# Reordering the opening of a two-block transformer kernel: modulation slabs ahead of the tokens, and their products on four column quarters of TensorE

### What is the reference?

```python
def modulate(h, shift, scale):
    return h * (1 + scale) + shift

cond_lat = jax.nn.silu(c)[:, None, :]
cond_ctx = jax.nn.silu(c_ctx)[None, None, :]
for i in range(DEPTH):
    m_lat = jnp.split(cond_lat @ ada_w[i] + ada_b[i], 6, axis=-1)
    m_ctx = jnp.split(cond_ctx @ ada_w[i] + ada_b[i], 6, axis=-1)
    a_lat = modulate(h_lat, m_lat[0], m_lat[1])
    a_ctx = modulate(h_ctx, m_ctx[0], m_ctx[1])
    ...
```

### What was edited?

The slabs of `ada_w[0]` are now issued by SyncE directly after the identity table: four, then the tokens, then four more with the first retention slab at place 6 among them, then the cos/sin table and two further retention slabs. The rows of small vectors and the broadcasts are issued by ScalarE's queue. TensorE starts on the slabs when the first group of vectors is turned and silu is taken; the other groups are turned after the second slab, the tokens after the fifth. Each slab's eight matmuls take a 128 x 32 stationary (two used columns, the rest zero) and go round the four column quarters of the array, two matmuls accumulating in each quarter's 32 PSUM partitions. VectorE copies all 128 partitions; a matmul with a 128 x 2 selector (`ada_pick`) sums the four partial rows and turns them to columns. Two splits of retention slabs move from the opening to behind the modulation of the tokens (ScalarE two, VectorE one), and the ring's release rule follows the new order.

```diff
+    slabs.insert(FIRST, slabs.pop(RAW_ONLY))
...
+FIRST = 6
+ADA_AT = [0, 1, 2, 3, 4, 5, 7, 8]
+
+
+def split_at(n):
+    return RAW_ONLY + n if n else FIRST
+
+
+def split_of(s):
+    return s - RAW_ONLY if s != FIRST else 0
...
-    if s >= RING + RAW_ONLY:
-        k.sy.wait_ge(k.used.h, s - RING - RAW_ONLY + 1)
+    if s - RING in ADA_AT:
+        k.sy.wait_ge(k.lo.h, s - RING + 1)
     elif s >= RING:
-        k.sy.wait_ge(k.lo.h, s - RING + 1)
+        k.sy.wait_ge(k.used.h, split_of(s - RING) + 1)
...
 def sp_setup(k):
     a, sy = k.a, k.sy
-    sy.dma_start(k.table0[:, :], a["table0"]).then_inc(*k.vectors.up(16))
-    sy.dma_start(k.ret_dec[:, :], a["ret_decay"].rearrange("d h -> (d h)").partition_broadcast(P)).then_inc(*k.vectors.up(16))
-    sy.dma_start(k.alog[:, :, :].rearrange("p l h -> p (l h)"),
-                 a["a_log_2"].rearrange("l h -> (l h)").partition_broadcast(P)).then_inc(*k.vectors.up(16))
-    sy.dma_start(k.dtb[:, :, :].rearrange("p l h -> p (l h)"),
-                 a["dt_bias_2"].rearrange("l h -> (l h)").partition_broadcast(P)).then_inc(*k.vectors.up(16))
+    sy.dma_start(k.table0[:, :], a["table0"]).then_inc(*k.table2.up(16))
+    for _ in range(4):
+        sp_slab(k)
+    for half, src in enumerate((a["x"], a["ctx"])):
+        sy.dma_start(k.tok[:, half, :, :], src[0].rearrange("(a p) n -> p a n", p=P)).then_inc(*k.tokens.up(16))
+    for _ in range(5):
+        sp_slab(k)
+    sy.dma_start(k.t1tab[:, :], a["table1"]).then_inc(*k.table1.up(16))
+    for _ in range(2):
+        sp_slab(k)
+    for _ in range(2):
+        sp_side(k)
+    sp_slab(k)
+
+
+def act_loads(k):
+    a, s = k.a, k.s
     for g, srcs in enumerate(k.groups):
         r0 = 0
         for x in srcs:
-            sy.dma_start(k.rows[r0:r0 + x.shape[0], g, :], x).then_inc(*k.vectors.up(16))
+            landed = k.vectors if g else k.table2
+            s.dma_start(k.rows[r0:r0 + x.shape[0], g, :], x).then_inc(*landed.up(16))
             r0 += x.shape[0]
-    for half, src in enumerate((a["x"], a["ctx"])):
-        sy.dma_start(k.tok[:, half, :, :], src[0].rearrange("(a p) n -> p a n", p=P)).then_inc(*k.tokens.up(16))
-    sy.dma_start(k.t1tab[:, :], a["table1"]).then_inc(*k.table1.up(16))
-    for _ in range(RING - 1):
-        sp_slab(k)
-    for _ in range(RAW_ONLY):
-        sp_slab(k)
-    for _ in range(2):
-        sp_side(k)
+    s.dma_start(k.ret_dec[:, :], a["ret_decay"].rearrange("d h -> (d h)").partition_broadcast(P)).then_inc(*k.vectors.up(16))
+    s.dma_start(k.alog[:, :, :].rearrange("p l h -> p (l h)"),
+                a["a_log_2"].rearrange("l h -> (l h)").partition_broadcast(P)).then_inc(*k.vectors.up(16))
+    s.dma_start(k.dtb[:, :, :].rearrange("p l h -> p (l h)"),
+                a["dt_bias_2"].rearrange("l h -> (l h)").partition_broadcast(P)).then_inc(*k.vectors.up(16))
 
 
...
+    g.memset(k.ada_in[:, :, :], 0.0).then_inc(*k.pool.up())
...
+    k.s.wait_ge(*k.pool.at(1))
+    k.s.activation(k.ada_in[:, :, 0:2], k.par[:, 0, 0:2 * KD].rearrange("p (v i) -> p i v", v=2), ACT.Silu).then_inc(
+        *k.act.up())
     k.s.wait_ge(*k.vectors.now())
     k.s.activation(k.decay[:, 0:2 * RET_H], k.ret_dec[:, :], ACT.Exp).then_inc(*k.act.up())
     act_hi(k)
-    act_hi(k)
-    act_hi(k)
+
...
 def dve_setup(k):
-    for g, srcs in enumerate(k.groups):
-        r0 = sum(x.shape[0] for x in srcs)
-        k.v.wait_ge(*k.group_turned.at(g + 1))
-        k.v.tensor_copy(k.par[:, g, 0:r0], k.AB[g % 4][:, 0:r0]).then_inc(*k.par_ready.up())
-    for n in range(8):
-        half, tt, q = n // 4, n // 2 % 2, n % 2
-        k.v.wait_ge(*k.token_turned.at(n + 1))
-        k.v.tensor_copy(k.hb[:, half, 4 * q:4 * q + 4, tt * P:(tt + 1) * P],
-                        k.AB[2 * tt + q][:, :].rearrange("p (k t) -> p k t", k=4)).then_inc(*k.tokens_done.up())
-    k.v.wait_ge(*k.act.at(2))
-    k.v.tensor_scalar(k.decay[:, 2 * RET_H:4 * RET_H], k.decay[:, 0:2 * RET_H], -1.0, None, ALU.mult).then_inc(*k.dve.up())
-    for n in range(RAW_ONLY):
-        k.v.wait_ge(*k.ada_sum.at(n + 1))
-        k.v.tensor_copy(k.row[:, n * T:(n + 1) * T], k.GB[n % 2][0][0:2, 0:T]).then_inc(*k.lo.up())
-    dve_lo(k)
-    dve_lo(k)
-    k.v.wait_ge(*k.ada_turned.at(1))
+    v = k.v
+    dve_group(k, 0)
+    v.wait_ge(*k.table2.now())
+    v.tensor_reduce(k.ada_pick[:, :], k.ident.rearrange("p (j c) -> p c j", j=4)[:, 0:2, :], axis=AX.X, op=ALU.add).then_inc(
+        *k.dve.up())
+    for n, at in enumerate(ADA_AT):
+        if at == FIRST + 1:
+            dve_lo(k)
+        v.wait_ge(*k.ada_sum.at(n + 1))
+        v.wait_ge(*k.ada_turned.at(n - 1))
+        v.tensor_copy(k.ada_rows[:, n % 2, :], k.GB[n % 2][0][:, 0:T]).then_inc(*k.lo.up())
+        if n == 1:
+            for g in range(1, len(k.groups)):
+                dve_group(k, g)
+            v.wait_ge(*k.act.at(3))
+            v.tensor_scalar(k.decay[:, 2 * RET_H:4 * RET_H], k.decay[:, 0:2 * RET_H], -1.0, None, ALU.mult).then_inc(
+                *k.dve.up())
+        if n == 4:
+            for i in range(8):
+                half, tt, q = i // 4, i // 2 % 2, i % 2
+                v.wait_ge(*k.token_turned.at(i + 1))
+                v.tensor_copy(k.hb[:, half, 4 * q:4 * q + 4, tt * P:(tt + 1) * P],
+                              k.AB[2 * tt + q][:, :].rearrange("p (k t) -> p k t", k=4)).then_inc(*k.tokens_done.up())
+    v.wait_ge(*k.ada_turned.at(RAW_ONLY))
     m = k.mods1[:, 0, 0:2 * KD, :]
-    k.v.tensor_tensor(m, k.AB[0][:, 0:4 * KD].rearrange("p (n v) -> p n v", v=2),
-                      k.par[:, 1, 0:2 * KD].unsqueeze(2).broadcast_to([P, 2 * KD, 2]), ALU.add).then_inc(*k.dve.up())
-    k.v.wait_ge(*k.dve.now())
+    v.tensor_tensor(m, k.GB[0][1][:, 0:4 * KD].rearrange("p (n v) -> p n v", v=2),
+                    k.par[:, 1, 0:2 * KD].unsqueeze(2).broadcast_to([P, 2 * KD, 2]), ALU.add).then_inc(*k.dve.up())
+    v.wait_ge(*k.dve.now())
     m = k.mods1[:, 0, KD:2 * KD, :]
-    k.v.tensor_scalar(m, m, 1.0, None, ALU.add).then_inc(*k.mods_ready.up())
-
-
-def pe_setup(k):
+    v.tensor_scalar(m, m, 1.0, None, ALU.add).then_inc(*k.mods_ready.up())
+
+
...
+def pe_ada_turn(k, n):
+    k.te.wait_ge(k.lo.h, ADA_AT[n] + 1)
+    for c in range(2):
+        at = 4 * n + 2 * c
+        m = k.te.matmul(k.GB[0][1][:, at:at + 2], k.ada_rows[:, n % 2, c * P:(c + 1) * P], k.ada_pick[:, :], start=True,
+                        stop=True)
+    m.then_inc(*k.ada_turned.up())
+
+
+def pe_setup(k):
+    te = k.te
+    te.wait_ge(*k.table2.now())
+    pe_group(k, 0)
+    te.wait_ge(*k.act.at(2))
+    for n, at in enumerate(ADA_AT):
+        ws = k.raw[at % RING][:, :].rearrange("p (k c) -> p k c", k=KD)
+        te.wait_ge(*k.at_slot[at])
         if n >= 2:
-            te.wait_ge(k.lo.h, n - 1)
+            te.wait_ge(k.lo.h, ADA_AT[n - 2] + 1)
         for i in range(KD):
-            m = te.matmul(k.GB[n % 2][0][0:2, 0:T], k.cact[:, i:i + KD + 1:KD], ws[:, i, :], start=i == 0,
-                          stop=i == KD - 1)
+            m = te.matmul(k.GB[n % 2][0][QUARTERS[i % 4], 0:T], k.ada_in[:, i, :], ws[:, i, :], start=i < 4, stop=i >= 4)
         m.then_inc(*k.ada_sum.up())
-    te.wait_ge(k.lo.h, RAW_ONLY)
-    te.wait_ge(*k.tokens_done.at(8))
-    for n in range(2 * KD):
-        m = te.transpose(k.AB[0][:, 2 * n:2 * n + 2], k.row[:, n * P:(n + 1) * P], k.ident[0:2, 0:2])
-    m.then_inc(*k.ada_turned.up())
+        if n:
+            pe_ada_turn(k, n - 1)
+        if n == 1:
+            te.wait_ge(*k.vectors.now())
+            for g in range(1, len(k.groups)):
+                pe_group(k, g)
+        if n == 4:
+            pe_tokens(k)
+    pe_ada_turn(k, RAW_ONLY - 1)
 
 
...
+    act_hi(k)
+    act_hi(k)
 
 
...
+    dve_lo(k)
...
-    k.row = m.take("modulation_rows", [2, 2 * D])
+    k.ada_in = m.take("ada_in", [P, KD, P // 4])
+    k.ada_rows = m.take("ada_rows", [P, 2, T])
+    k.ada_pick = m.take("ada_pick", [P, 2])
```

More of the change, by code:

```diff
@@ L459, in act_hi @@
 def act_hi(k):
-    s = RAW_ONLY + k.n["act"]
+    i = k.n["act"]
+    s = split_at(i)
     if s >= len(k.slabs):
@@ L465, in act_hi @@
     k.s.wait_ge(*k.at_slot[s])
-    k.s.wait_ge(k.used.h, max(s - RAW_ONLY - HIGHS + 1, 0))
-    k.s.activation(k.w_hi[s % HIGHS][:, 0:n], k.raw[s % RING][:, 0:n], ACT.Copy).then_inc(*k.hi.up())
+    k.s.wait_ge(k.used.h, max(i - HIGHS + 1, 0))
+    k.s.activation(k.w_hi[i % HIGHS][:, 0:n], k.raw[s % RING][:, 0:n], ACT.Copy).then_inc(*k.hi.up())
 def dve_lo(k):
-    s = RAW_ONLY + k.n["dve"]
+    i = k.n["dve"]
+    s = split_at(i)
     if s >= len(k.slabs):
@@ L475, in dve_lo @@
     n = slab_size(k, s)
-    k.v.wait_ge(k.hi.h, s - RAW_ONLY + 1)
-    k.v.tensor_tensor(k.w_lo[s % RING][:, 0:n], k.raw[s % RING][:, 0:n], k.w_hi[s % HIGHS][:, 0:n].bitcast(F32),
+    k.v.wait_ge(k.hi.h, i + 1)
+    k.v.tensor_tensor(k.w_lo[s % RING][:, 0:n], k.raw[s % RING][:, 0:n], k.w_hi[i % HIGHS][:, 0:n].bitcast(F32),
                       ALU.subtract).then_inc(*k.lo.up())
 def pe_slab(k):
```

(38 more changed lines are left out.)

### What does the profiler show before the change?

One profiled execution on the slowest core, in us unless ns is written; L12 is line 12 of the kernel. 1 busy time (PEld: TensorE's weight loads), 2 busy tenths in 40 slices (PEclk: granted clock), 3 DMA queues, 4 the chain that ended last, 5 costly groups with the idle time before them and its releaser, 6 DMA issues.

```text
span 2985.8 us, 61177 instructions
## 1 busy us (share of the span) xinstructions
PE 2828.6 (95%) x26596; PEld 2675.9 (90%) x26596; DVE 2008.2 (67%) x2887; ACT 1226.4 (41%) x1633; POOL 336.9 (11%) x331
## 2 busy tenths in 40 slices
PE   7999998999999998998999989999999998999999
PEld 4888886999999877988999988999999998988998
DVE  4787686777776797677646765676565577647654
ACT  2222324444444334434544422455454444144643
POOL 5000001202001121004010020020020101000301
PEclk9999998999999998999998999999999999999999
DMA  7454353899996786998655622456576663233664
GB/s 272 124 173 156 117 166 114 224 256 279 257 270 194 209 246 184 265 289 218 183 162 153 165 62 86 114 169 179 166 194 168 172 169 101 87 105 114 178 166 131
DMA packets 747400, 525.15 MB, mean 176 GB/s; under 512 B 19370, under 2 KB 711788, under 8 KB 747004
## 3 DMA queue, kind: packets, MB, share of 16 engines
q1 hardware_dynamic: 743004, 516.18, 60.4%
q0 software_dynamic: 4128, 5.06, 0.6%
HBM read 520.07 MB, written 2.94 MB: 175 GB/s over the span
## 4 chain that ended last, share of the span: by engine, by line
PE 40%; DVE 9%; ACT 6%; issue 5%; DMA 1%; POOL 0%; DVEq 0%; SPq 0%; ACTq 0%; POOLq 0%
PE bank L497 11%; PE bank L499 11%; PE bank L498 11%; ACT weights_hi L467 4%; DVE weights_lo L477 2%; DVE conv_out L2304 1%; PE bank L2478 1%; PE bank L2470 1%; PE bank L2482 1%; PE bank L1453 1%; PE bank L526 1%; DMA weights_raw<-in_ffn_w 1%; DVE side_sums_odd L598 0%; DVE side_sums L598 0%; PE bank L1445 0%
## 5 line engine op out<-in xcount | busy, mean ns | idle before, releaser
L477 DVE TENSOR_TENSOR weights_lo<-weights_raw,weights_hi 128x2048 fp32r<-128x2048 f32 (+3 forms) x414 | 853.9, 2063 | 367.5 <-ACT weights_hi L467 367.2
L467 ACT ACTIVATE weights_hi<-weights_raw 128x2048 fp32r<-128x2048 f32 (+3 forms) x414 | 709.3, 1714 | 628.5 <-PE bank L499 498.9
L497 PE MATMUL bank<-ffn_in_hi,weights_hi 128*128 128x256 f32 x1184 | 343.9, 290 | 20.1 <-DVE ffn_in_lo L1223 10.5
L498 PE MATMUL bank<-ffn_in_lo,weights_hi 128*128 128x256 f32 x1184 | 338.9, 286 | 0.0
L499 PE MATMUL bank<-ffn_in_hi,weights_lo 128*128 128x256 f32 x1184 | 338.5, 286 | 0.0
L497 PE MATMUL bank<-mix_in_hi,weights_hi 128*128 128x256 f32 x960 | 284.2, 296 | 6.8 <-DVE mix_in_lo L1988 3.7
L497 PE MATMUL bank<-mac_in_hi,weights_hi 128*128 128x256 f32 x1024 | 288.7, 282 | 1.6 <-DVE mac_prod L2087 1.1
L499 PE MATMUL bank<-mac_in_hi,weights_lo 128*128 128x256 f32 x1024 | 289.8, 283 | 0.0
L498 PE MATMUL bank<-mac_in_lo,weights_hi 128*128 128x256 f32 x1024 | 289.4, 283 | 0.0
L498 PE MATMUL bank<-mix_in_lo,weights_hi 128*128 128x256 f32 x960 | 276.5, 288 | 0.0
L499 PE MATMUL bank<-mix_in_hi,weights_lo 128*128 128x256 f32 x960 | 276.1, 288 | 0.0
(11 more groups left out here) (434 smaller groups left out, 7017.7 us busy)
## 6 DMA issues: line engine op xcount, KB each, us to landing
weights_raw<-in_ffn_w SPq DMA_DIRECT2D x132, 512.0 KB, 6.4
weights_raw<-in_w_in SPq DMA_DIRECT2D x120, 512.0 KB, 5.1
side_weights<-in_ada_w SPq DMA_DIRECT2D x86, 576.0 KB, 4.4
weights_raw<-in_ffn_wg SPq DMA_DIRECT2D x88, 512.0 KB, 4.0
weights_raw<-in_ffn_wu SPq DMA_DIRECT2D x88, 512.0 KB, 5.3
weights_raw<-in_ffn_wd SPq DMA_DIRECT2D x64, 704.0 KB, 4.6
weights_raw<-in_ffn_w SPq DMA_DIRECT2D x48, 704.0 KB, 7.3
side_weights<-in_ada_w SPq DMA_DIRECT2D x112, 256.0 KB, 3.1
```

Of the source, the lines that this page charges most:

```text
L467: k.s.activation(k.w_hi[s % HIGHS][:, 0:n], k.raw[s % RING][:, 0:n], ACT.Copy).then_inc(*k.hi.up())
L477: k.v.tensor_tensor(k.w_lo[s % RING][:, 0:n], k.raw[s % RING][:, 0:n], k.w_hi[s % HIGHS][:, 0:n].bitcast(F32), ALU.subtract).then_inc(*k.l ...
L497: k.te.matmul(out, l[0], r[0], start=first, stop=False)
L498: k.te.matmul(out, l[0], r[1], start=False, stop=False)
```

### How fast was the old version?

| what | value |
|---|---|
| time, median of 3 | 2984.95 us (2981.44 to 2986.52) |
| profiled execution: time, span | 2987.08 us, 2985.8 us |
| busy share: PE, DVE, ACT, POOL | 95%, 67%, 41%, 11% |
| mean granted TensorE clock | 0.97 |
| DMA over the span, and from 0 to 60 us | 176 GB/s; 323 GB/s, 19.40 MB |
| loads from 0 to 60 us: one weight slab; tokens; table | 1024 KB; 2 x 1024 KB; 544 KB |
| loads from 0 to 60 us: bias expansion | 64 x 28 KB |
| chain of waits, share of the span: PE, DVE, ACT, issue, DMA | 40%, 9%, 6%, 5%, 1% |

### What was predicted before the run?

DMA was taken to bound the opening: 3 us start, 34 us of loads and 3 us of finish put modulation at about 40 us, 15 us earlier; less 1.5 us given back, net 13.5 us, giving 2971.5 us, range 2965 to 2980.

### What happened to the run time?

The kernel needs nearly the same time, 0.48% less.

The changed kernel took 2970.97 us (median of 4, 2966.42 to 2974.61) beside 2984.05 us of the kernel before on the same chip: ratio 0.9952, 95% interval [0.9937, 0.9967]. That is 13.1 us, or by the interval 10 to 19 us. The profiled execution took 2972.39 us.

A forecast was written before the change was run, and what follows sets the result against it.

The forecast's parts named there:

- the opening's gain comes off the end: Whole kernel: TensorE has no gap behind the opening (50.00 of 50 us busy), so time lost there should come off the end.
- DMA sets the opening, with the last slab at 37 us: Opening: 12.9 MB up to the last modulation slab take 34 us at 379 GB/s, from a start at 3 us.
- the quarters overlap, 0.9 us a slab: Slab products on TensorE: a quarter of 3.47 us, some 0.9 us a slab, hidden under DMA's 2.8 us.
- the 3 us of the forecast: End of the opening: last product, copy, selector and sum take 3 us, so modulation is final at about 40 us.
- the moved splits are a cost of 1.5 us: Behind the modulation: the second retention slab's low part, 2.30 us, now runs there and gives back perhaps 1.5 us.
- the net is 13.5 us: Whole kernel: modulation 15 us earlier, less perhaps 1.5 us given back, nets 13.5 us, for 2971.5 us.
- the gain up to the modulation: Opening: modulation final at about 40 us in place of 55.14 us, 15 us earlier.
- The strongest counter-case: Opening: quarters don't overlap, 3.47 us a slab, modulation at about 49 us, 2985 us; chances within 0.2% 0.11, slower 0.03.
- The loss of 6 us feared in late splits and side loads: Within the no-gain case: late splits and side loads held behind a retention slab cost 6 us or more.

### Why the time came out near the forecast, and which steps missed

**The main cause.** The kernel is 13.1 us faster because layer 0's modulation is final at 43.65 us in place of 55.14 us and the first projection starts at 45.89 us in place of 57.91 us. The last modulation slab was multiplied from 39.49 us, where TensorE's eight slab products had ended at 49.7 us, and the sum of the bias no longer stands behind two long operations of VectorE. No part of the change that was tried alone does this, and the quarter products, the move of the small rows to ScalarE's queue and the moved splits are each needed for the whole. From 10 us on three things ran side by side in the kernel before and ended within 8 us of each other: TensorE's products (to 49.7 us), the landing of the slabs (the first retention slab at 47.16 us), and VectorE's low parts of retention slabs ahead of the bias sum (to 54.8 us). All had to move. With the slab products on one quarter again the first projection is 7.7 us later (53.61 us), with the small rows on SyncE's queue again 9.4 us (55.31 us), with the splits put back 6.1 us (51.97 us); the quarter products alone in the old kernel move it by nothing (58.13 us; time ratio 0.9995).

One part stays unproven: that the slabs stand ahead of the tokens. Two kernels with the quarter products and the moved splits, and with the small rows still ahead of the first slab on SyncE's queue, differ in this order and in the order of TensorE's turns that follows it. With the old order the modulation was final at 52.20 us, with the new one at 53.08 us (time ratios 0.9988 and 0.9986). So the gain of the loads came only when the rows left SyncE's queue; the old order with moved rows was not run.

**That the opening's gain comes off the end** was forecast from a TensorE without gaps behind it, and holds: the lead is 12.0 us at the first projection, 11.9 us at the retention output near 150 us, 12.3 us at the first FFN near 510 us. Over the kernel before, the changed one and six variants the time follows the start of the first projection, within the scatter of the runs.

**That DMA sets the opening, with the last slab at 37 us** (12.9 MB at 379 GB/s, from 3 us on) was right in kind. TensorE waited for slabs three times, 7.5 us in all. The term was too small by 2.5 us: the last slab was multiplied from 39.49 us. Up to 39.4 us the queues of SyncE, Pool and ScalarE had moved 12.28 + 0.88 + 0.32 = 13.5 MB, not 12.9 MB, which at 379 GB/s is 1.6 us more. The nine slabs, the tokens and the identity are only 11.7 of SyncE's 12.28 MB; the other 0.6 MB belongs to loads issued behind the last modulation slab. And DMA dipped to 258 GB/s from 12 to 16 us, (379 - 258) x 4 us = 0.48 MB or about 1.3 us. These two add up to 2.9 us, by an estimate from the windows.

Why DMA dipped stays open. A full ring of weight slots is not the reason: with all eight matmuls of a slab in one quarter the first slot came free at 17.02 + 0.41 = 17.43 us in place of 12.68 + 0.42 = 13.10 us, and DMA moved 272 GB/s from 12 to 16 us and 405 GB/s from 16 to 24 us, much as after the change (258 and 403 GB/s). With the small rows on SyncE's queue there was no such dip: 357 GB/s from 13 to 24 us, 386 GB/s from 20 to 30 us.

**That the quarters overlap, 0.9 us a slab** was right in kind at full clock: 1.07 us from the first start to the last end, against 3.64 us on one quarter, 3.4 times as fast where four times was forecast. It missed the clock. TensorE now waited for slabs, and its clock fell: it was busy 1.07 us of the 6 us from 20 to 26 us, at a granted clock of 0.50, and at 0.50 again from 39 to 44 us, which is 1.2 GHz. In the kernel before, busy with the slower products, it had 1.00 from 22 to 50 us. The last slab and its selectors ran at that clock, and the stretch from there to the final modulation took 4.16 us, not the 3 us of the forecast. With the bias expansion held until the modulation was final, the same stretch found the clock at 1.00 and took 2.66 us. The Trainium skill, "TensorE: Matmul & The Clock Gate", Part 1, states that the throttled clock is the default and activity releases it; the traces agree. So part of the cheaper product is given back: 1.93 us in place of 1.07 us for the last slab. Of the overlap the Trainium skill, "TensorE: Matmul & The Clock Gate", Part 3, has 2.38 times for three column tiles and 3.07 times for four row tiles; the 3.4 times here, for four column tiles of 256 float32 columns, is of that kind.

**That the moved splits are a cost of 1.5 us** is the step that failed. They cost nothing that the trace shows: the lead did not shrink behind the first projection. They are a gain of 6.1 us at the first projection: with the splits put back it started at 51.97 in place of 45.89 us. Of this 5.3 us come from VectorE, where in program order a low part that waits for a late slab stood ahead of the bias sum (modulation final at 48.98 in place of 43.65 us); the other 0.8 us came behind the modulation, where ScalarE first finished another high part. It could be read in the kernel before, here its timeline from 50 to 55 us:

```profile
50.10 2.27 DVE L477 TENSOR_TENSOR weights_lo<-weights_raw,weights_hi 128x2048 fp32r<-128x2048 f32 x1
50.23 1.15 PE L771 MATMUL bank<-ident_ones,modulation_rows 2*128 2x2 f32 x16 [0.51 <-DVE modulation_rows L728]
...
52.54 2.29 DVE L477 TENSOR_TENSOR weights_lo<-weights_raw,weights_hi 128x2048 fp32r<-128x2048 f32 x1 [0.17 <-ACT weights_hi L467]
...
54.75 0.18 DVE L733 TENSOR_TENSOR modulation<-bank,vectors 128x32 f32<-128x32 f32 x1
```

TensorE's last turn ended at 50.23 + 1.15 = 51.38 us, but the sum came at 54.75 us, behind the low parts at 50.10 and 52.54 us. The forecast took modulation from the rows of TensorE and DMA alone and never asked what stood before the sum on the engine that made it.

**That the net is 13.5 us** was in part luck, nearer than its terms: the gain up to the modulation was forecast as 15 us and was 11.5 us, the cost behind it as 1.5 us and was none, and the two misses partly cancel. The measured 13.1 us has an interval of 10 to 19 us, so it can't tell 13.5 from 12.0 us; the traces show 12.0 us as the part that belongs to the opening, and what the measured time has beyond it stays open.

**The strongest counter-case**, quarters that don't overlap, was built as a kernel, with all eight matmuls of a slab in one quarter: modulation was final at 51.4 us, not 49 us, and the time 2979.6 us, not 2985 us. The loss of 6 us feared in late splits and side loads did not come.

### What carries over to other kernels?

A start-up phase is the latest of several streams, and a change that shortens one of them may measure as nothing until the others move: the same quarter products were worth 0 us alone and 7.7 us at the first projection beside the other parts. For each wait that ends such a phase, read the program order of the engine that does the last small operation, not only of the engine that makes its data: a long operation on late data ahead of it can hold it, here by 5.3 us. And ask of a faster engine what it will wait for next, and what clock it will have when the data comes.

### What did the runs show of the hardware beyond that?

Eight float32 matmuls of 128x256 with a 32-column stationary took 3.64 us in one column quarter and 1.07 us spread over four, both at full clock. Spread over four at the half clock they took 1.94 us, which is only 1.8 times the 1.07 us.

DMA moved more in all when Pool's copies between places in DRAM ran beside the slab loads: 381 GB/s from 24 to 39.4 us after the change. With these copies held until the modulation was final, slabs and tables alone moved at 353 GB/s from 24 to 38 us. But in that same run slabs and tokens without them moved at 402 GB/s from 16 to 24 us, so 353 GB/s is no ceiling. The Trainium skill, "DMA: Bandwidth & Descriptors", section "Specifications", gives about 358 GB/s as the limit of HBM for one core, half of what a stack gives its two cores. This kernel ran on one core, and its windows of 402 GB/s and 403 GB/s lie above that figure; the measurement decides.
